# Reading projection weights straight from the f32 inputs instead of from a converted bf16 copy

**Trace summary.** How to read it: one execution, slowest core, us unless ns; L and a number is a source line. 1 busy time by engine, 2 the same in 40 slices (tenths; PEclk the granted TensorE clock), 3 DMA queues, 4 the chain that set the end, 5 groups by cost and what they waited for, 6 DMA issues and landing times.

```text
span 6578.0 us, 74484 instructions; the slowest of 8 cores (6537.1 to 6578.0 us)
## 1 busy us (share of the span) xinstructions
PE 5202.2 (79%) x26288; PEld 2404.3 (37%) x26288; DVE 1783.3 (27%) x3175; ACT 2334.3 (35%) x3508; POOL 230.0 (3%) x210
## 2 busy tenths in 40 slices
PE   0012203899999999999999999999999999999998
PEld 0012102444444444444444444444444444444443
DVE  4101001141323232323232333223222323232323
ACT  3212003252525252525252525253424343343334
POOL 1111120000000000000000000000000000000000
PEclk9995555999999999999999999999999999999999
DMA  8999998544454445444544453445344534453433
GB/s 117 155 156 186 185 97 215 167 136 137 140 165 128 135 144 164 134 138 141 167 127 138 138 167 128 140 142 167 130 140 140 168 130 136 141 167 134 133 134 112
DMA packets 966539, 956.76 MB, mean 145 GB/s; under 512 B 181068, under 2 KB 928588, under 8 KB 966178
## 3 DMA queue, kind: packets, MB, share of 16 engines
q1 hardware_dynamic: 739938, 823.02, 40.6%
q0 software_dynamic: 226240, 128.99, 14.5%
HBM read 987.06 MB, written 107.48 MB: 166 GB/s over the span
## 4 chain that ended last, share of the span: by engine, by line
PE 65%; issue 17%; ACT 8%; DVE 5%; DMA 2%; POOL 2%; DVEq 0%; ACTq 0%; POOLq 0%; SPq 0%
PE ps L497 45%; PE ps L651 13%; PE ps L885 3%; POOL wall L260 2%; ACT L238 2%; DVE X L241 2%; ACT xn_t L238 1%; ACT tmp_t L238 1%; PE ps L584 1%; DMA wring<-wall 1%; ACT gv_t L238 1%; DVE gv_t L241 1%; ACT cs_t L238 1%; DMA nas<-yt_t 1%; PE ps L666 1%
## 5 line engine op out<-in xcount | busy, mean ns | idle before, releaser
L497 PE MATMUL ps<-hT,wring 128*128 128x512 bf16 (+1 forms) x13824 | 2880.1, 368 | 705.7 <-DMA wring<-wall 527.3
L497 PEld LDWEIGHTS ps<-hT,wring 128*128 128x128 bf16 x13824 | 1287.9, 102 | 2184.5 <-issue 806.6
L651 PE MATMUL ps<-gluT,wring 128*128 128x512 bf16 (+1 forms) x4464 | 918.9, 365 | 246.5 <-DVE gluT L241 243.9
L238 ACT ACTIVATE tmp_t<-ps 128x512 f32<-128x512 f32 (+1 forms) x882 | 487.9, 556 | 1165.4 <-PE ps L497 1148.1
L238 ACT ACT_TABLE_LOAD x465 | 596.6, 1283 | 407.0 <-PE ps L497 143.7
L241 DVE TENSOR_TENSOR tmp_t<-ps,tmp_t 128x512 f32<-128x512 f32 (+1 forms) x576 | 368.3, 640 | 1314.7 <-PE ps L497 851.8
L651 PEld LDWEIGHTS ps<-gluT,wring 128*128 128x128 bf16 x4464 | 412.6, 100 | 732.3 <-issue 270.2
L238 ACT ACTIVATE tmp_t<-ps,pc 128x512 f32<-128x512 f32 (+1 forms) x432 | 275.1, 646 | 979.5 <-PE ps L497 964.8
L241 DVE TENSOR_TENSOR gluT<-ps,tmp_t 128x512 bf16<-128x512 f32 (+1 forms) x144 | 92.1, 640 | 1439.9 <-ACT tmp_t L238 1424.9
L238 ACT ACTIVATE X<-ps,pc 128x512 f32<-128x512 f32 (+1 forms) x144 | 93.0, 646 | 887.9 <-PE ps L651 887.9
L885 PE MATMUL ps<-wring,mT 128*128 128x512 bf16 (+1 forms) x1056 | 265.8, 413 | 66.3 <-DVE mT L241 23.4
(11 more groups left out here) (103 smaller groups left out, 2822.2 us busy)
## 6 DMA issues: line engine op xcount, KB each, us to landing
wring<-wall SPq DMA_DIRECT2D x396, 1024.0 KB, 5.8
wring<-wall SPq DMA_DIRECT2D x288, 768.0 KB, 4.9
wring<-wall SPq DMA_DIRECT2D x144, 992.0 KB, 5.0
wall<-w_in POOLq DMA_DIRECT2D x40, 1024.0 KB, 81.7
X<-xp POOLq DMA_DIRECT2D x32, 512.0 KB, 5.8
yp<-yt_t POOLq DMA_DIRECT2D x32, 512.0 KB, 4.8
dA_t<-wall SPq DMA_DIRECT2D x18, 768.0 KB, 7.1
wall<-w_in POOLq DMA_DIRECT2D x16, 768.0 KB, 49.2
```

The lines of the kernel that those rows point to most:

```text
L238: S.op("act", lambda e: e.activation(out=out, in_=in_, func=func, **kw), reads=reads, writes=writes)
L497: ins = e.matmul(bank_ap(b, NT), lhsT=wring[:, s, kk, col0:col0 + 128], rhs=rhs_of(kk), start=(kk == 0), stop=(kk == 7))
L651: ins = e.matmul(bank_ap(b, NT), lhsT=dBf[:, k * 128:(k + 1) * 128], rhs=gluT[:, j, k:k + NT], start=(k == 0), stop=(k == KB - 1))
```

**Timings so far.**

| | before |
|---|---|
| timed runs, us | 6900.84 and 7357.33, median 7129.09 |
| profiled execution, us | 6580.0 |
| its span on the slowest core, us | 6578.0 |
| spans of the 8 cores, us | 6537.1 to 6578.0 |
| granted TensorE clock, mean of a core | 0.925 to 0.929 |
| TensorE matmul busy | 5202.2 us (79%) |
| ScalarE / VectorE / GpSimd busy | 35% / 27% / 3% |
| DMA engines by queue, share of 16 engines | hardware queue 40.6%, software queue 14.5% |
| HBM read / written | 987.06 MB / 107.48 MB |

**Computes.**

```python
h = rmsnorm(x, norm_g)
proj = h @ w_in            # 13 column groups of 1024
a_b, a_c, a_x, a_z, b_in, b_z, c_u, c_v, c_z, g_a, g_b, g_c = split(proj)
y_a = a_b * dwconv3(a_c * a_x) * silu(a_z)
y_b = silu(layernorm(dwconv31(glu(b_in)) + conv_b_b)) * silu(b_z)
y_c = gelu(c_u) * chunk_mix(layernorm(gelu(c_v))) * silu(c_z)
m = sum_k sigmoid(g_k + gate_b[k]) * (y_k @ w_branch[k])
x = x + m @ w_out
```

**Patch.**

`emit_conversions` is no longer called. `wload` reads the dense blocks from `w_in`, `w_branch` and `w_out` as f32 with a GpSimd DMA that writes bf16 to the ring slot; a block with several column groups becomes two, three or four transfers. The diagonal blocks DA and DB still go through `wall` and SyncE's queue. The loads of activations and of the norm vectors, and the stores of results, move from the GpSimd queue to SyncE's. The resource of a slot is split into four parts.

```diff
+        def wsrc(l, key):
+            name, i = key
+            wi = w_in[l]
+
+            def cols(a, n):
+                return wi[:, a:a + n].rearrange("(k p) n -> p k n", p=128)
+            if name == "A":
+                return [(cols(g * 1024 + i * 128, 128), g * 128, 128) for g in range(4)]
+            if name == "B1":
+                return [(cols(4096 + g * 1024 + i * 256, 256), g * 256, 256) for g in range(2)]
+            if name == "CV":
+                return [(cols(8192 + i * 512, 512), 0, 512)]
...
+            if name == "G":
+                return [(cols(10240 + g * 1024 + i * 128, 128), g * 128, 128) for g in range(3)]
+            if name == "BR":
+                return [(w_branch[l, g][:, i * 128:(i + 1) * 128].rearrange("(k p) n -> p k n", p=128), g * 128, 128)
+                        for g in range(3)]
+            if name == "O":
+                return [(w_out[l][:, i * 512:(i + 1) * 512].rearrange("(k p) n -> p k n", p=128), 0, 512)]
...
-        emit_conversions(0)
-        emit_conversions(1)
...
             if key[0] in ("DA", "DB"):
                 src = wall[l, blk].rearrange("(p a) n -> p (a n)", p=128)[:, 0:ncols]
                 dst = wring[:, s].rearrange("p k n -> p (k n)")[:, 0:ncols]
+                DMA(dst, src, (("wall", l, blk),), WR(s), "w%d" % s)
             else:
-                src = wall[l, blk].rearrange("(k p) n -> p k n", p=128)[:, :, 0:ncols]
-                dst = wring[:, s, :, 0:ncols]
-            DMA(dst, src, (("wall", l, blk),), (("w", s),), "w%d" % s)
+                parts = wsrc(l, key)
+                for i, (src, c0, n) in enumerate(parts):
...
+                    DMA(wring[:, s, :, c0:c0 + n], src, (), wres, "w%d_%d" % (s, i), eng="pool")
...
+        def WR(s):
+            return tuple(("w", s, i) for i in range(4))
...
-                DMA(xv[0:rows, s, :], T["xsrc"][s * 128:s * 128 + rows, :], (), RX(T, s), "x%d" % s, eng=T.get("xeng", "pool"))
+                DMA(xv[0:rows, s, :], T["xsrc"][s * 128:s * 128 + rows, :], (), RX(T, s), "x%d" % s, eng="sp")
...
-            load_gcb(l, "sp" if first else "pool")
+            load_gcb(l, "sp")
```

More of the change, by code:

```diff
@@ L280, in convert @@
             DMA(dst, src, (), (("wall", l, blk),), lane, eng="pool")
+        def wsrc(l, key):
[9 more added lines that the diff above has]
+                return [(cols(8192 + i * 512, 512), 0, 512)]
+            if name == "B2":
+                return [(cols(6144 + i * 512, 512), 0, 512)]
+            if name == "CUZ":
+                return [(cols(7168 + g * 2048 + i * 256, 256), g * 256, 256) for g in range(2)]
+            if name == "G":
[5 more added lines that the diff above has]
+                return [(w_out[l][:, i * 512:(i + 1) * 512].rearrange("(k p) n -> p k n", p=128), 0, 512)]
+            raise KeyError(key)
         def emit_conversions(l):
@@ L430, in build_diag @@
                 flat = wring[:, s].rearrange("p k n -> p (k n)")
-                res = (("w", s),)
+                res = WR(s)
                 lane = "ds%d" % s
@@ L479, in wload @@
                 dst = wring[:, s].rearrange("p k n -> p (k n)")[:, 0:ncols]
+                DMA(dst, src, (("wall", l, blk),), WR(s), "w%d" % s)
             else:
-                src = wall[l, blk].rearrange("(k p) n -> p k n", p=128)[:, :, 0:ncols]
-                dst = wring[:, s, :, 0:ncols]
-            DMA(dst, src, (("wall", l, blk),), (("w", s),), "w%d" % s)
-            return s
+                parts = wsrc(l, key)
+                for i, (src, c0, n) in enumerate(parts):
+                    if len(parts) == 1:
+                        wres = WR(s)
+                    elif len(parts) == 2:
+                        wres = (("w", s, 2 * i), ("w", s, 2 * i + 1))
+                    else:
+                        wres = (("w", s, i),)
+                    DMA(wring[:, s, :, c0:c0 + n], src, (), wres, "w%d_%d" % (s, i), eng="pool")
+            return s
+        def WR(s):
+            return tuple(("w", s, i) for i in range(4))
         def chk(s, l, key):
@@ L499, in f @@
                 return ins
-            PE(f, tuple(reads) + (("w", s),), PSR(b))
+            PE(f, tuple(reads) + WR(s), PSR(b))
         def xview(T):
@@ L633, in body @@
                 ACT(yt_t[0:KA - 1, 0, :], ps[0:KA - 1, bA2 * 512:bA2 * 512 + D], AF.Copy, PSR(bA2, bA2 + 1), (("yt", 0),))
-                DMA(T["dst_a"](l), yt_t[0:KA - 1, 0, :], (("yt", 0),), (), "yt0", eng="pool")
+                DMA(T["dst_a"](l), yt_t[0:KA - 1, 0, :], (("yt", 0),), (), "yt0")
             COPY(gluT[:, :, 0:KB - 1], T["halo_b"](l), ("hal_b", "zhal", "chal"), tuple(("gluT", j) for j in range(8)))
@@ L653, in f @@
                     return ins
-                PE(f, (("gluT", j), ("w", sD)), PSR(b))
+                PE(f, (("gluT", j),) + WR(sD), PSR(b))
                 ci = cs_ctr[0] % 2
@@ L723, in body @@
                 ACT(yt_t[0:KB - 1, 1, :], ps[0:KB - 1, bB2 * 512:bB2 * 512 + D], AF.Copy, PSR(bB2, bB2 + 1), (("yt", 1),))
-                DMA(T["dst_b"](l), yt_t[0:KB - 1, 1, :], (("yt", 1),), (), "yt1", eng="pool")
+                DMA(T["dst_b"](l), yt_t[0:KB - 1, 1, :], (("yt", 1),), (), "yt1")
             for j in range(9):
@@ L747, in f @@
                         return ins
-                    PE(f, ("hT", ("w", sV[h])), PSR(b2 + h))
+                    PE(f, ("hT",) + WR(sV[h]), PSR(b2 + h))
             def c1_s1(s):
@@ L784, in c1_s4 @@
                     ACT(v_t[0:rows, s, :], gv_t[0:rows, gi, :], AF.Copy, (("gv", gi),), (("v", s),))
-                    DMA(T["dst_v"](l), gv_t[0:rows, gi, :], (("gv", gi),), (), "gv%d" % gi, eng="pool")
+                    DMA(T["dst_v"](l), gv_t[0:rows, gi, :], (("gv", gi),), (), "gv%d" % gi)
             for s in range(NS):
@@ L888, in f @@
                         return ins
-                    PE(f, tuple(("mT", c) for c in range(8)) + (("w", sO[h]),), PSR(b2 + h))
+                    PE(f, tuple(("mT", c) for c in range(8)) + WR(sO[h]), PSR(b2 + h))
                 TT(xv[0:rows, s, :], xv[0:rows, s, :], ps[0:rows, b2 * 512:b2 * 512 + D], ALU.add,
@@ L941, in body @@
                         o_mm(s)
-                DMA(gcb[:, 0, :], final_g.partition_broadcast(128), (), ("gcb0",), "gcb0", eng="pool")
+                DMA(gcb[:, 0, :], final_g.partition_broadcast(128), (), ("gcb0",), "gcb0")
                 for s in range(NS):
@@ L948, in body @@
                         ALU.mult, ALU.mult, RX(T, s) + (("st", 24 + 8 + s), "gcb0"), (("yt", yi),))
-                    DMA(T["ydst"][s * 128:s * 128 + rows, :], yt_t[0:rows, yi, :], (("yt", yi),), (), "yt%d" % yi, eng="pool")
+                    DMA(T["ydst"][s * 128:s * 128 + rows, :], yt_t[0:rows, yi, :], (("yt", yi),), (), "yt%d" % yi)
         tiles = []
```

**After the run.** Change in run time: +4.3%.

The kernel after is slower. Its timed runs have a median of 7,004.3 us (6,827.0 to 7,357.8, 11 runs) against 6,891.9 us (6,574.0 to 7,362.0, 10 runs); the ratio to the kernel before is 1.0427, with a 95% interval of 1.035 to 1.0504. The ratio leaves out runs in which the cores of one die had a lower clock, and is therefore not the ratio of the medians. The profiled execution took 6,917.5 us, its slowest core 6,916.0 us, against 6,580.0 and 6,578.0.

A forecast was written before the change was run, and what follows sets the result against it. The prediction took DMA to bound the start and TensorE the rest, with small packets starving TensorE after the change. 6,578 - 1,100 + 890 + 2,510 gave 8,880 us, 97 GB/s gave 7,550; it took 8,200, between 7,000 and 9,600.

The forecast's parts named there:

- the shorter start: Before the first prompt tile: conversions go, and 890 us replace the old 1,100 us.
- two sample bodies: Small bodies before the first prompt tile: they become transfers of 380 us each behind 130 us of setup.
- The price of a packet: Software queue's converting transfers: 67 ns a packet before, 58 ns estimated without large X and yp packets, over 16 engines.
- The A blocks: A stage of each body: a block of 4,096 packets takes 14.8 us where its 35 matmuls take 7.4.
- second sum: Whole kernel at 97 GB/s written: an A block takes 10.8 us, a G and BR pair 16.2, total 7,550 us.
- The other blocks hide: Prompt bodies: loads of blocks other than A, G and BR cost TensorE no time.
- The transfer term: Prompt bodies: TensorE starves for A, G and BR blocks, 157 us a body, 2,510 us in all at 58 ns.
- the first sum: Whole kernel at 58 ns a packet: 6,578 - 1,100 + 890 + 2,510 = 8,880 us.
- the middle: Whole kernel: 8,200 us, taken between the totals of 8,880 and 7,550 us.

**Why the forecast had the direction right and the size wrong.**

The main cause of the slowdown is that the weight blocks are now read as f32 in converting pieces of 512 B, again for every body: each such piece is a packet of 41 ns (median), and in the stage of the gate and branch blocks (G and BR, 6,144 packets a pair) TensorE gets a pair every 12.1 to 12.6 us where it needs one every 10.7. With the same bytes read in rows of 384 or 512 adjacent columns (and so the projections of other weights) the kernel took 6,470.0 us in one execution against 6,917.5, and was faster than the kernel before's 6,580.0; G and BR took 1,371 us in all, as before the change, and not 1,597. The second cause is the result stores moved to SyncE's queue: they hold up the next tile's diagonal block `dA_t` of the 3-tap convolution, for which TensorE waited up to 26 us at a tile, 169 us at seven tiles in all. Loading that block earlier as well brought the kernel to 6,398.4 us, 0.9652 of the time before (0.9527 to 0.9777). Part of the loss is clock: core 7's matmuls, busy for 5,193 us before, were busy for 5,331 us after, 138 of the 255 us by which this core is slower.

- **Direction and mechanism.** The forecast was 8,200 us in the profile, between 7,000 and 9,600, with 0.80 for slower; it took 6,917.5. The forecast said that transfers in small pieces would starve TensorE in the stages that use weights fastest (the A blocks, and G and BR) and cost more than the shorter start wins. In G and BR they did, in A they did not. The bodies grew by 592 us, the start shrank by 277.
- **The start.** It was priced at 890 us, from two sample bodies of 380 us behind 130 us of setup. Measured: 897 us. The total held, in part by luck. The price supposed engines kept at a share of 1 by packets of 58 ns; from 135 us to the first prompt tile the share was 1.09 in the mean and not even: 0.81 to 0.83 up to 450 us, 1.39 from 450 to 600 us. So these bodies were not bound by packets all the way.
- **The price of a packet is the step that failed.** The forecast took 58 ns for each packet, an average over all converting packets of the start, and divided by 16 engines, 3.6 ns a packet in all. A piece of 256 B written takes 44.6 ns in the mean, and packets overlap: in the G and BR stage the DMA share (packet time over the time of 16 engines) is 1.37, so a packet costs 44.6 / 16 / 1.37 = 2.0 ns. The trace before had shown shares of 1.07 to 1.26, and dividing by 16 ignored them. G and BR were to lose 12.2 us a pair, 1,560 us in all, and lost 227 us.
- **The A blocks.** They were to come every 14.8 us and cost 950 us. In layer 1 they lost 6 us in all. At the price above a block needs 8.3 us where TensorE takes 7.6, and about half of the eight blocks had come before the stage began, into the four slots; the forecast gave nothing for that. Its second sum took 97 GB/s from the window with conversions alone (7,550 us; its own terms give 7,580), and this too was too slow: 129 GB/s were written in G and BR.
- **"The other blocks hide" was wrong.** The stage of the B1 blocks and the 31-tap convolution lost 111 us. A B1 block can be loaded only when the convolution before has freed its slot, and TensorE reaches it 10.6 us after that; a transfer of 10.6 us in the median and its issue do not fit, where 5.8 us did. With the same pieces read from a bf16 copy, half the bytes, most of these stages were back at 91 us. The output projection lost 57 us and the stages between (CV, B2 and CUZ) 10 us. In rows of adjacent columns the output projection was back at 411 us (405 before); its own pieces are the same there, so its loss came from the transfers of G and BR before it.
- **The moved stores were not priced at all.** The A stage of layer 0 grew by 181 us, nearly all of it in the seven tiles whose `dA_t` was issued behind the four stores of a prompt tile before. Two causes overlap here. With `dA_t` issued early and nothing else changed, 53 us came back in this stage, and the kernel took 6,892.9 us, which is among the lowest times of the kernel after (6,827 to 6,917 us), since the next A blocks were then the late ones. With adjacent columns alone, 2 us came back in this stage; with both, 130 us. In the kernel before, with the same transfers moved and nothing else changed, the profile rose by 365 us, to 6,945.5: there the weight loads stand on that queue too.
- **The errors partly cancelled.** The transfer term was 2,510 us in the first sum and about 1,180 in the second, of which the forecast took the middle; the two stages that it was made for lost 233 us (227 in G and BR, 6 in A of layer 1). Terms worth 181, 111, 57 and 10 us were missing, 359 of the 592 us.

Two simple readings of the main cause were tried and fell. The f32 bytes are not enough: in rows of adjacent columns they cost G and BR nothing (1,371 us against 1,370). The number of packets is not enough: with 2.1 million converting packets from the bf16 copy, half the bytes each, G and BR lasted 86 us in every body of cores 0 to 3 (granted clock 0.943 to 0.947). GpSimd's issuing is not the limit: it was busy for the same 41 us a stage there. Packet and bytes add up, 22 ns and 38 ns for each 1,024 B read, and the sum passes TensorE's pace of 10.7 us a pair only when both are high. By the medians a pair costs 6,144 x 41 / 16 / 1.37 = 11.5 us after the change, 9.0 us with the same packets and half the bytes, and 7.4 us with the same bytes in 2,048 packets; these are estimates, with the overlap of 1.37 taken for all three. What stays open is the last 51 us of A in layer 0 and 74 us of the B1 stage, which both edits together left, and why packets overlap by no more than 1.37 to 1.39; none of it was tried.

The Trainium skill, "DMA: Bandwidth & Descriptors", section "Why small descriptors are slow (HBM only)", puts the fixed overhead of a packet inside the DMA engine at 3 of 11 cycles for a 256 B descriptor, 27%, and names 32 B of descriptor metadata beside it. Of these 32 B no run shows a time. Here the part of the fit that doesn't grow with the bytes is 22 of the 32 ns that a converting packet of 256 B read takes, and 22 of 41 at 512 B. The measurement decides: the fixed part of a converting packet's time is well above 27%.

**What to carry to other kernels.**

Price a stream of small converting transfers by packet and by bytes, from the records of packets of that size, and divide by the share that the busiest window reaches, not by 1. Compare it with TensorE's pace stage by stage, and count the blocks that the slots hold when a stage begins: about 12.5 us against 10.7 cost 227 us here, and 8.3 us against 7.6 cost 6 us, since half of the blocks had come before. Look at the busy time of the same matmuls too: behind a wait of 25 us, 32 of them took 8.8 us instead of 6.9. When a transfer moves to another engine's queue, list what stands behind it there, since stores that wait for the last arithmetic of a tile hold up the next tile's first load (up to 26 us here).

**What the runs showed that was not expected.**

- A transfer from GpSimd that does not convert was packed: with the weights read from a bf16 copy, all these loads left in 156,672 packets of 4,096 B, sixteen pieces of 256 B in one. One that converts, even between two 16-bit types, made a packet of every piece: with it the software queue carried 2,119,552 packets instead of 396,160.
- A converting packet's median time follows the bytes read, not those written: 41 ns for 512 B read, with 256 or 512 B written, and 60 ns for 1,024 B read, with 512 or 1,024 B written.
- A gap at a tile's start can pay for itself. During the 25 us wait for `dA_t` the next three A blocks arrived; with the wait taken away, their 35 matmuls each took 12.6 to 13.8 us in the mean instead of 7.6.
- In the run that read the bf16 copy without converting, cores 2 to 5 ran the first four or five bodies, and cores 1 and 7 the last five or six, at a granted clock of about 0.81, with G and BR at 103.6 us instead of 85.7 and no wait. Its total of 7,203.4 us, read without its stages, would have confirmed that the number of packets is the cost.
